# On TensorE, a step's value product and a slot's sum are issued ahead of the filler pieces

## The diff under test

In every step TensorE now issues the scores of the next step, then (where there is one) the slot's sum and the value products of the step before, and the filler pieces last. Nothing is added or taken out, and the other engines' programs are as they were.

```diff
                 n = NM * p + k
                 if n + 1 < NM * NH:
                     pe_qk(n + 1)
-                for item in WORK.get(n, []):
-                    pe_piece(*item)
                 if n >= 2 and (n - 2) % NM in ENDS:
                     pe_denom(4 * ((n - 2) // NM) + ENDS.index((n - 2) % NM))
                 if n:
                     pe_pv(n - 1)
+                for item in WORK.get(n, []):
+                    pe_piece(*item)
         pe_pv(NM * NH - 1)
```

## The computation

```python
def reference(x, mem, ...):
    xn = rmsnorm(h, attn_norm_g)
    qa, ka, va, qf, kf, vf, zf = split(xn @ w_in)        # 16 heads of 128
    qa, ka = rope(qa), rope(ka)
    # MoBA: own block causally, and the 3 past blocks of 256 keys with the best q . mean(k)
    s = q @ k.T * SCALE ; s[not chosen] = NEG ; o_moba = softmax(s) @ v
    # FoX: all past keys, the summed log forget gates added to the scores
    s = q @ k.T * SCALE + c[t] - c[s]         ; o_fox  = softmax(s) @ v
    h = h + concat(o_moba, o_fox) @ w_o
    h = h + cross_attention(h, mem) ; h = h + conv_ffn(h)
    return rmsnorm(h)
```

## Where the time went without the edit

| | |
|---|---|
| time, median of 3 runs | 2621.79 us (2620.28 to 2631.16) |
| the profiled execution | 2627.17 us, span of its slowest core 2626.1 us |
| spans of the 8 cores | 2610.7 to 2626.1 us |
| PE busy | 2533.8 us, 96% |
| VectorE busy | 1516.3 us, 58% |
| ScalarE busy | 1094.2 us, 42% |
| GpSimd busy | 507.1 us, 19% |
| `dacc` addition, L1702 | x576, 448.6 us |
| value products, L1065 | x1280, 243.3 us |
| score products, L1035 | x1280, 245.0 us |

### One profiled run, no edit

How to read it: one execution, slowest core, us unless ns; L and a number is a source line. 1 busy time by engine, 2 the same in 40 slices (tenths; PEclk the granted TensorE clock), 3 DMA queues, 4 the chain that set the end, 5 groups by cost and what they waited for, 6 DMA issues and landing times.

```text
span 2626.1 us, 63229 instructions; the slowest of 8 cores (2610.7 to 2626.1 us)
## 1 busy us (share of the span) xinstructions
PE 2533.8 (96%) x22932; PEld 1888.1 (72%) x22932; DVE 1516.3 (58%) x2676; ACT 1094.2 (42%) x2180; POOL 507.1 (19%) x519
## 2 busy tenths in 40 slices
PE   6989999999999999999998999999999999999997
PEld 4666677777777777777777766688888888844444
DVE  4657567776665444567778743677777777610004
ACT  4547565444446555565445513533323232310001
POOL 0012333221000000233222174500000000012220
PEclk9999999999999999999999999999999999999999
DMA  9856333433222322233436653843343543374443
GB/s 256 261 127 155 96 90 92 106 103 72 48 60 63 59 45 52 66 90 94 106 103 148 176 89 57 201 82 74 73 81 67 102 78 68 61 179 82 68 82 133
DMA packets 104143, 265.66 MB, mean 101 GB/s; under 512 B 12336, under 2 KB 36512, under 8 KB 103328
## 3 DMA queue, kind: packets, MB, share of 16 engines
q0 software_dynamic: 33696, 111.20, 24.4%
q1 hardware_dynamic: 70144, 150.42, 19.1%
HBM read 346.71 MB, written 26.05 MB: 142 GB/s over the span
## 4 chain that ended last, share of the span: by engine, by line
PE 85%; DMA 6%; DVE 3%; issue 3%; ACT 1%; SPq 1%; POOL 1%; DVEq 0%; ACTq 0%; POOLq 0%
PE ps L1286 24%; PE ps L880 18%; PE ps L889 12%; PE ps L1305 10%; PE ps L1065 4%; PE ps L1035 4%; PE ps L1177 3%; PE ps L902 2%; PE ps L1321 1%; DMA sb_wk<-wh 1%; PE ps L1147 1%; PE ps L1166 1%; DMA csq_d<-sb_cs 1%; DMA sb_rk<-rk_d 1%; PE ps L982 1%
## 5 line engine op out<-in xcount | busy, mean ns | idle before, releaser
L1702 DVE TENSOR_TENSOR sb_dacc<-sb_P,sb_dacc 128x516 f32<-128x516 bf16 x576 | 448.6, 779 | 216.4 <-ACT sb_P L1398 159.5
L880 PE MATMUL ps<-sb_x,sb_wk 128*128 128x512 bf16 x1920 | 461.5, 380 | 7.6 <-DVE sb_cs L1592 3.8
L889 PE MATMUL ps<-sb_wv,sb_x 128*128 128x128 bf16 x7168 | 449.8, 219 | 1.5 <-DMA sb_wv<-wh 0.9
L889 PEld LDWEIGHTS ps<-sb_wv,sb_x 128*128 128x128 bf16 x7168 | 423.9, 98 | 15.9 <-issue 3.3
L1286 PE MATMUL ps<-sb_xg,sb_wsb 128*128 128x258 bf16 x3328 | 371.0, 272 | 0.0
L1286 PEld LDWEIGHTS ps<-sb_xg,sb_wsb 128*128 128x128 bf16 x3328 | 322.5, 97 | 47.0
L1559 ACT ACTIVATE sb_y<-sb_t,sb_convb,sb_convw 128x512 f32<-128x512 f32 x176 | 143.3, 814 | 432.4 <-DVE sb_t L1922 432.4
L880 PEld LDWEIGHTS ps<-sb_x,sb_wk 128*128 128x128 bf16 x1920 | 186.7, 98 | 184.1 <-issue 12.3
L1305 PE MATMUL ps<-sb_aT,sb_wd 128*128 128x512 bf16 x1232 | 266.1, 379 | 0.0
L1397 ACT ACTIVATE sb_P<-ps,sb_fb,sb_rS 128x258 bf16<-128x258 f32 x320 | 181.3, 567 | 191.9 <-PE ps L1035 160.4
L1065 PE MATMUL ps<-sb_P,sb_VV 128*128 128x258 bf16 (+1 forms) x1280 | 243.3, 272 | 11.7 <-ACT sb_osb L1405 6.0
(11 more groups left out here) (206 smaller groups left out, 3180.5 us busy)
## 6 DMA issues: line engine op xcount, KB each, us to landing
sb_xp<-xr SPq DMA_DIRECT2D x64, 512.0 KB, 8.2
sb_cs<-csk_d SPq DMA_DIRECT2D x64, 512.0 KB, 3.7
sb_wsb<-wup POOLq DMA_DIRECT2D x52, 512.0 KB, 6.9
sb_wd<-wdn POOLq DMA_DIRECT2D x64, 352.0 KB, 5.6
sb_m<-mask_d SPq DMA_DIRECT2D x42, 258.0 KB, 3.7
sb_cs<-csq_d SPq DMA_DIRECT2D x32, 258.0 KB, 3.1
sb_hT<-xh SPq DMA_DIRECT2D x4, 2064.0 KB, 26.1
hres_d<-sb_hT SPq DMA_DIRECT2D x16, 516.0 KB, 19.7
```

The lines of the kernel that those rows point to most:

```text
L880: ins = pe.matmul(ps[:, BANK[i], 0:n], lhsT=w[:, kc, :], rhs=src[:, kc, c0:c0 + n], start=(kc == 0), stop=(kc == KC - 1))
L889: ins = pe.matmul(ps[:, BANK[i], 128 * t:128 * t + 128], lhsT=src[:, kc, c0:c0 + 128], rhs=wvv[:, kc, :], start=(kc == 0), stop=(kc == KC ...
L1702: dve.tensor_tensor(out=dacc[:], in0=P[:], in1=dacc[:], op=ALU.add).then_inc(s_da, 1)
```

## Timing with the edit

New time over old: 1.0051, so slower.

The changed kernel takes 2639.11 us, the kernel before 2625.4 us in the same series (medians of 20 executions each); the ratio is 1.0051, 95% interval 1.0036 to 1.0067, some 13 us slower. In some executions, whatever the kernel, the cores of a die ran at a lower granted clock: the ratios leave out the executions that this made over 1% longer, and what is read from spans and traces leaves out cores with a clock under 0.99 (in the trace of the run with the sum alone, cores 4 to 7). In the profiled executions, as a mean of the eight cores, the last value product of the heads starts at 1494.2 us before and at 1505.2 us after; from there to the end it is 1125.3 and 1125.6 us. So the loss lies in the heads.

A forecast was written before the change was run, and what follows sets the result against it. It took TensorE to bound the heads, busy for 96.13 of 100 us. New waits of 18 us and some 6 us, less 8 us given back, summed to +16 us, so 2637 us, range 2618 to 2664 us.

The forecast's parts named there:

- TensorE sets the time; the change can only win from waits that are there: In the heads TensorE is busy for 96.13 of 100 us; value products wait only 4.5 us for masks, 1.6 for osb.
- A mask and a fix are already ready too late for the new order, read from two places of the timeline: MoBA heads: at 643.71 us a mask has no slack left; at 1302.74 us a fix brings a new 0.15 us wait.
- 12% of 300 masked or fixed steps newly wait 0.5 us: 18 us: Of some 300 masked or fixed steps in the heads, an estimated 12% would wait 0.5 us each, 18 us in all.
- FoX heads have enough slack: In FoX heads, two steps less the filler pieces of a step, about 1.8 us, were expected to be enough slack.
- The first value product of a slot waits for the copy behind a finished piece: 6 us: ScalarE may copy a finished piece before osb: 64 slots, a third of them waiting 0.3 us, some 6 us.
- The distances between filler pieces stay the same: On TensorE the distance from one filler piece to the next was to stay the same; no cost was put on it.
- -8 us given back, as ScalarE and VectorE stall less on earlier sums and value products: Earlier sums and value products let ScalarE and VectorE stall less: perhaps -8 us, mostly out of the waits of the pieces.

## Afterwards

### Why the kernel got slower, and where the forecast was right for wrong reasons

**The main cause.** The value products lost the cover of the filler pieces. TensorE ran its products in the order in which the program has them, so a value product whose operand isn't ready now stops the filler work behind it, while before that work ran in the meantime. TensorE's waits in front of the value products rise from 11.2 to 22.6 us (mean of the eight cores), and its last value product of the heads starts 11.0 us later. With the old order put back in 70 of the 640 steps (value products of steps 11 and 28 of a head, and all of head 14) the waits fall to 14.2 us, and the mean span of a core over all executions falls from 2629.8 to 2625.0 us, where it was 2619.8 us before: 4.8 of 10.0 us return (the 2629.8 us are of another series than the rest). With the new order in those 70 steps alone it is 2624.5 us, 4.8 us (3.8 to 5.8) over before. With TensorE's new order kept whole and only VectorE's block choice moved behind the mask, the 5.2 us of waits at step 28 went away, 0.8 us came up at step 29, and the mean span fell by 2.3 us (0.5 to 4.1). That last run shows that this part is the wait, not the order of products itself.

**The other half.** The slot's sum, which the change also issues earlier, costs on its own: with the sum alone moved ahead of the filler pieces the mean span rose by 4.6 us (2.8 to 6.4). There the sum waited 9.4 instead of 3.0 us, on one core, for the folded `dacc` of VectorE, and the gate product 10.3 instead of 7.7 us. That is nearly the 5.2 us that stay when the 70 steps are put back. That the sum makes up all of these is not shown: in the kernel with the 70 steps put back the value products still wait 3.0 us more than before, beside late starts (starts behind the usual distance from the product before) of 2.2 us more at the gate product and 2.0 us more at the sum, and some 7 us are given back elsewhere.

The steps of the forecast, one by one.

**TensorE sets the time; the change can only win from waits that are there.** Right. No product went away, and TensorE stayed the busy one (96% of the span before and after).

**A mask and a fix are already ready too late for the new order, read from two places of the timeline.** Wrong by one step. The value products of step n stand in the new order behind the scores of step n+2, and the forecast set them behind the scores of step n+1. The mask that was ready at 643.71 us belongs to scores that started at 641.17 us; its value products would stand behind the scores at 645.65 us, which end at 646.03 us: a slack of 2.3 us, not of nothing. The fix that ended at 1302.74 us belongs to scores that started at 1299.63 us; its value products would stand behind the scores at 1304.44 us, which end at 1304.82 us: a slack of 2.1 us, not a wait of 0.15 us. The usual slack is two steps less one filler piece, as the forecast itself had it for the FoX heads, and it is mostly enough. A wait arises only where VectorE is held up longer than that, as by the 2.8 us of the block choice.

**12% of 300 masked or fixed steps newly wait 0.5 us: 18 us.** The term that was most mis-sized. On core 2, 15 such steps waited, 5%, for 0.9 us each, where 4 had waited before; as a mean of the cores the waits for masks and fixes rose from 5.1 to 13.1 us, by 8 us.

**FoX heads have enough slack.** Nearly: the first head waits 2.0 us instead of 0.6 for its fixes, and steps 0 and 4 of some heads wait 1.7 us in all for the copy of the output bank.

**The first value product of a slot waits for the copy behind a finished piece: 6 us.** The mechanism was right, the size too large: these waits rose from 6.0 to 9.5 us, by 3.5 us. At step 12 it is a constant chain of 1.82 us (copy of V, copy of the output bank) out of which 0.22 us of other TensorE work was taken.

**The distances between filler pieces stay the same.** Not everywhere. The slot's sum used to stand between the end of a K piece and the gate product that waits for that piece's rotation; moved ahead of the piece, it no longer fills that time, and the gate product waits 2.2 us more in all. With the sum alone moved much the same appeared (10.3 instead of 7.7 us on one core), so this part is the sum's. The forecast gave the earlier sum no cost at all, only a part in the give-back, and that is the step that failed beside the slack: alone it cost 4.6 us.

**-8 us given back, as ScalarE and VectorE stall less on earlier sums and value products.** Close in size, 7.1 us: the mask's transposes -3.3, K and Q pieces -2.3, others -1.5 us. Whether the reason given is the right one was not tested.

The forecast's total, +16 us, stood near the measured 13 us (11.0 us at the end of the heads) by luck: two terms that were too large by 12 us together stood in for 6 us that it did not have: 2.2 us at the gate product, 0.8 us at the sum, and 3.3 us of late starts of value products beyond their named waits. Of these, 2.2 us belong to the same waits, 12 on a core before and 26 after: such a product starts later than its idle time says (26.6 us against 22.4 us in all, before 13.2 against 11.2), since that time begins only at the end of the product before, which the profile models. The remaining 1.1 us stay open.

The Trainium skill, "TensorE: Matmul & The Clock Gate", in the section "Architectural detail: the array is 16× 32×32, not 1× 128×128", says that VectorE's and ScalarE's queues are strictly first in, first out, and that TensorE's may only draw weight loads ahead. The traces agree: the mask, whose exponential had ended 5 us earlier, came 0.22 us after the start of the choice's last operation and not ahead of the choice, and all filler products stood behind the waiting value product for 0.97 us.

### What to carry to other kernels

Work that waits for nothing should stand ahead of work that waits for another engine, just where that other engine runs late; find these places by listing the waits step by step, since a few steps out of hundreds can hold most of them: here 70 of 640 held 8.3 of 11.4 us of new waits, and half of the loss. Before reading a slack out of a timeline, fix which step each row belongs to: one step off turned 2 us of slack into none. When two things are moved at once, move each alone, and do not judge a cost of a few microseconds by the slowest core or by one trace: the sum alone left the slowest core's time at 0.9997 of before, and cost 4.6 us in the mean span of all cores and executions. A late mask may be cheaper to cure in the queue of the engine that makes it than by the order of the engine that waits.

### What was not expected of the hardware

Nothing in single instructions: products of the same kind started 110 ns (258 columns), 216 ns (512) and 56 ns (128) apart in both orders. What was new is how exactly the waits repeat: step 12 waits 1.00 us in heads 2, 3, 5, 11, 12 and 13 alike, on core 2.
